# A decoder step on one core: output projection, norm, routing, experts and combining as one stage, and a group norm without a reciprocal per tile

**Profile.** One profiled execution on the slowest core, in us unless ns is written; L12 is line 12 of the kernel. 1 busy time (PEld: TensorE's weight loads), 2 busy tenths in 40 slices (PEclk: granted clock), 3 DMA queues, 4 the chain that ended last, 5 costly groups with the idle time before them and its releaser, 6 DMA issues. The chain is left out here.

```text
span 2677.1 us, 40791 instructions
## 1 busy us (share of the span) xinstructions
PE 2178.6 (81%) x16260; PEld 1433.2 (54%) x16260; DVE 949.9 (35%) x1992; ACT 540.6 (20%) x1169; POOL 561.6 (21%) x571
## 2 busy tenths in 40 slices
PE   4999889957549999494778997699999786499994
PEld 3778789836523333384766665354544475233333
DVE  4436367572312122203223664333433413121223
ACT  1321123210101111000103553233343201011110
POOL 0014123210033332100002332433330000333322
PEclk7999999968769999696687998799999886699996
DMA  2232210012539996224110001545264525399962
GB/s 66 67 99 63 101 71 27 12 36 63 188 111 376 378 374 242 100 63 121 40 36 7 1 2 40 188 143 172 95 216 143 178 63 183 116 377 371 376 246 100
DMA packets 183220, 378.20 MB, mean 141 GB/s; under 512 B 51717, under 2 KB 115749, under 8 KB 157038
## 3 DMA queue, kind: packets, MB, share of 16 engines
q1 hardware_dynamic: 137118, 320.50, 32.9%
q0 software_dynamic: 38656, 50.83, 5.8%
q10 hardware_dynamic: 7264, 4.36, 0.6%
HBM read 467.78 MB, written 48.01 MB: 193 GB/s over the span
## 5 line engine op out<-in xcount | busy, mean ns | idle before, releaser
L1798 PE MATMUL banks<-slots,work 128*64 128x512 f32 x1536 | 343.4, 600 | 1.0 <-DMA slots<-in_moe_wup,overflow_weight_rows 0.9
L382 PE MATMUL banks<-slots,work 128*128 128x260 f32 x1152 | 260.5, 390 | 4.6 <-DMA work<-in_nsa_wo 1.4
L2783 PE MATMUL banks<-slots 128*128 128x508 f32 x512 | 242.8, 599 | 17.5 <-ACT slots L2877 17.5
L382 PEld LDWEIGHTS banks<-slots,work 128*128 128x128 f32 x1152 | 223.5, 194 | 41.2 <-issue 5.7
L1798 PEld LDWEIGHTS banks<-slots,work 128*64 128x64 f32 x1536 | 106.3, 138 | 204.4 <-issue 202.1
L2877 DVE COPY slots<-banks 64x256 f32<-64x256 f32 x256 | 108.0, 422 | 209.9 <-PE banks L2723 207.3
L1824 PE MATMUL banks<-slots,work 128*64 128x512 f32 x768 | 175.3, 598 | 3.6 <-DVE work L1876 3.6
L2694 POOL DMA_INDIRECT slots<-in_cache_kv,work x128 | 129.6, 1012 | 219.1 <-PE banks L2723 168.0
L580 PE MATMUL banks<-slots,work 128*128 128x260 f32 x768 | 173.8, 385 | 0.0
L580 PEld LDWEIGHTS banks<-slots,work 128*128 128x128 f32 x768 | 144.5, 190 | 28.0 <-issue 6.6
L2877 ACT COPY slots<-banks 64x256 f32<-64x256 f32 x256 | 93.9, 367 | 230.2 <-PE banks L2723 228.0
(11 more groups left out here) (454 smaller groups left out, 3310.1 us busy)
## 6 DMA issues: line engine op xcount, KB each, us to landing
slots<-in_moe_wgate SPq DMA_DIRECT2D x32, 2048.0 KB
slots<-in_moe_wup SPq DMA_DIRECT2D x32, 2048.0 KB
slots<-in_moe_wdown SPq DMA_DIRECT2D x32, 2048.0 KB
slots<-in_cache_kv SPq DMA_DIRECT2D x128, 256.0 KB, 3.1
slots<-expert_result_rows SPq DMA_DIRECT2D x8, 1024.0 KB, 9.5
slots<-o_sample_win SPq DMA_DIRECT2D x8, 1024.0 KB, 14.3
o_sample_win<-in_cache_win SPq DMA_DIRECT2D x1, 8176.0 KB
work<-in_w_kv SPq DMA_DIRECT2D x12, 512.0 KB, 4.0
```

The costliest lines, as they stand in the source:

```text
L382: last = nc.tensor.matmul(c.pair[u][0:out_rows, s, :], ring[u][:, k, :], x[:, k, HALF * s:HALF * s + HALF], start=(k == 0), stop=(k == kt ...
L1798: last = mm(c.bank[v][SEAT * j:SEAT * j + SEAT, :], xt[v][:, k, SEAT * j:SEAT * j + SEAT], weights.gate_up_of[2 * s + j][:, k], start=(k = ...
L2783: last = mm(H[v][:, 0:KVH * NCMP_S], s.w1[:, v, j, :], s.xt[v][:, :, j % 8, j // 8:j // 8 + NCMP_S], start=(j == 0), stop=(j == 15))
```

**Starting point.**

| what, in the profiled execution | time |
|---|---|
| profiled execution, its own time; its span | 2678.84 us; 2677.1 us |
| group norm's last tiles: start of one tile's reciprocal to that of the next | 600.93 to 607.92 us |
| layer 0: warm-up of the projection; first projection matmul; last add to the residual ends | 615.55; 620.18; 677.40 us |
| layer 0: norm's first square; norm's last product ends | 677.70; 696.05 us |
| layer 0: first router load issued; first router matmul; logits moved | 696.31; 708.38; 726.34 us |
| layer 0: choices complete; seats complete; first list DMA; first gather of tokens | 736.07; 749.25; 750.18; 773.60 us |
| layer 0: last scatter of results; first load of results issued | 1076.18; 1086.65 us |
| layer 1: warm-up of the projection; first gather of tokens | 2154.32; 2313.09 us |

**Computes.**

```python
# rwkv7_mixer, after the recurrence (16 heads of 64)
mean = jnp.mean(o, axis=-1, keepdims=True)
var = jnp.mean(jnp.square(o - mean), axis=-1, keepdims=True)
o = ((o - mean) * lax.rsqrt(var + RW_GN_EPS)).reshape(B, T, D) * gn_w + gn_b
o = o + bonus.reshape(B, T, D)
return (o * g) @ w_o, s_T
...
h = h + y                                    # y: the mixer's output projection
h = h + hmoe(rmsnorm(h, ln_ffn[layer]), ...)
...
# hmoe: a group of 8 experts by argmax of x @ w_rg + b_rg, its two best by x @ w_re + b_re
w_top = p_g[:, None] * top_p / jnp.sum(top_p, axis=-1, keepdims=True)
hid = silu(x @ w_gate[e]) * (x @ w_up[e])
y = y + c * (hid @ w_down[e])                # c: the token's weight for expert e
```

**Patch.**

`rwkv_finish` now holds the store of the state as well. TensorE multiplies by a centring matrix instead of summing for the mean, and the eight tiles' variances go into one PSUM tile of 16 heads by 520 tokens, so that there are one square root and one reciprocal, of 16 partitions; eight matmuls spread the result over the features again. Per layer, projection, norm, routing, experts and combining are one stage. The sum of squares and the router's products are accumulated tile by tile between the projection's tiles, on the residual that is not yet normed; the norm's factor is multiplied into the logits, and into the experts' products through a fourth column of the lists. Token rows are turned, with the norm's gain, while VectorE makes the choices. The lists are made by ten matmuls of one-hot seats into PSUM in place of the DMAs. The first expert weights are issued behind the projection's own.

```diff
+def rwkv_finish(c):
...
+            sp.dma_start(c.flat(0), c.residual).then_inc(residual_in, 16)
+            sp.wait_ge(state_moved, 2)
+            sp.dma_start(io["o_prompt_wkv"][0, 0].rearrange("h i j -> i h j"),
...
+                        pe.wait_ge(gated_ready, k - 1)
+                    for s in range(2):
+                        last = nc.tensor.matmul(c.pair[k % 2][:, s, :], centre, o[:, k, HALF * s:HALF * s + HALF],
...
+                    j = k - 1
+                    pe.wait_ge(squared, j + 1)
+                    for s in range(2):
+                        last = nc.tensor.matmul(c.pair[2][0:NH, s, :], head_rows[:, 14 - 2 * j:30 - 2 * j],
+                                                squares[j % 2][:, HALF * s:HALF * s + HALF],
+                                                start=(j == 0), stop=(j == KT - 1))
...
+            pe.wait_ge(inverted, 1)
+            for k in range(KT):
...
+                for s in range(2):
+                    last = nc.tensor.matmul(c.pair[k % 2][:, s, :], spread[:, P * k:P * k + P],
+                                            deviation[:, HALF * s:HALF * s + HALF], start=True, stop=True)
...
+            for k in range(KT):
+                nc.scalar.activation(bonus[:, k, :], bonus[:, k, :], ACT.Identity, bias=c.vec("lnb", k)).then_inc(shifted, 1)
...
+                nc.scalar.activation(halves(squares[k % 2]), c.pair[k % 2], ACT.Square).then_inc(squared, 1)
+            act.wait_ge(bounded, 1)
+            nc.scalar.activation(deviation, deviation, ACT.Sqrt).then_inc(rooted, 1)
...
+            for k in range(KT):
+                dve.wait_ge(squared, k + 1)
+                nc.vector.tensor_tensor(halves(gated[:, k, :]), c.pair[k % 2], halves(g[:, k, :]),
+                                        ALU.mult).then_inc(gated_ready, 1)
...
+            nc.vector.tensor_scalar(halves(deviation), c.pair[2][0:NH], 1.0 / HD, GN_EPS, ALU.mult,
+                                    ALU.add).then_inc(bounded, 1)
+            dve.wait_ge(rooted, 1)
+            nc.vector.reciprocal(deviation, deviation).then_inc(inverted, 1)
+            for k in range(KT):
+                dve.wait_ge(spread_full, k + 1)
+                nc.vector.scalar_tensor_tensor(halves(out[:, k, :]), halves(gated[:, k, :]), c.vec("lnw", k),
+                                               c.pair[k % 2], ALU.mult, ALU.mult).then_inc(spread_taken, 1)
+                dve.wait_ge(bonus_ready, k + 1)
+                dve.drain()
+                nc.vector.tensor_tensor(out[:, k, :], out[:, k, :], bonus[:, k, :], ALU.add)
...
+def mixture(c, layer, src, out_weight):
...
+            for m in range(2):
+                sp.dma_start(ring[m], wv[:, :, P * m:P * m + P]).then_inc(ready[m], 16)
+            sp.dma_start(router[:, :, 0:NG], io["moe_wrg"][layer].rearrange("(k p) n -> p k n", p=P)).then_inc(router_in, 16)
+            sp.dma_start(router[:, :, NG:NL], io["moe_wre"][layer].rearrange("(k p) n -> p k n", p=P)).then_inc(router_in, 16)
+            sp.dma_start(bias[:, 0:NG], io["moe_brg"][layer:layer + 1, :]).then_inc(router_in, 16)
+            sp.dma_start(bias[:, NG:NL], io["moe_bre"][layer:layer + 1, :]).then_inc(router_in, 16)
...
+            for m in range(4, KT):
+                sp.wait_ge(projected, m - 3)
+                sp.dma_start(ring[m % 4], wv[:, :, P * m:P * m + P]).then_inc(ready[m % 4], 16)
+            weights.load_gate_up(sp, 0)
+            weights.load_down(sp, 0)
+            sp.wait_ge(projected, KT)
+            weights.load_gate_up(sp, 1)
+            weights.load_down(sp, 1)
...
+            for v in range(2):
+                sp.wait_ge(scattered[v], 16 * PAIRS // 2)
+            for n in range(NTILE):
+                m = P if n < TT else NB
+                pairs_of = c.expert_rows[2 * P * n:2 * P * n + 2 * m].rearrange("(p a) e -> p a e", a=2)
+                sp.dma_start(result_rows[0:m, n], pairs_of).then_inc(result_in[n], 16)
...
+            pool.wait_ge(projected, KT)
...
             pool.wait_ge(cleared, 1)
+            pool.wait_ge(lists_ready, 1)
+            pool.wait_ge(rows_stored, 32)
...
+            def tile(m):
+                pe.wait_ge(ready[m % 4], 16 * (m // 4 + 1))
+                if m >= 2:
+                    pe.wait_ge(added, m - 1)
+                for k in range(KT):
+                    for s in range(2):
+                        last = mm(c.pair[m % 2][:, s, :], ring[m % 4][:, k, :], src[:, k, HALF * s:HALF * s + HALF],
+                                  start=(k == 0), stop=(k == KT - 1))
+                last.then_inc(projected, 1)
+            def sums(m):
+                pe.wait_ge(added, m + 1)
+                if m == 0:
+                    pe.wait_ge(prepared, 1)
+                for s in range(2):
+                    mm(c.pair[2][0:64, s, :], wr[:, m, :], h[:, m, HALF * s:HALF * s + HALF],
+                       start=(m == 0), stop=(m == KT - 1), skip_group_check=True)
+                pe.wait_ge(squared, m + 1)
+                for s in range(2):
+                    last = mm(c.pair[2][64:96, s, :], c.ones[:, 0:32], squares[m % 2][:, HALF * s:HALF * s + HALF],
+                              start=(m == 0), stop=(m == KT - 1), skip_group_check=True)
+                last.then_inc(logits if m == KT - 1 else summed, 1)
+            warm_up(c, c.bank[7], 7)
+            pe.wait_ge(router_in, 64)
+            mm(c.bank[6][:, 0:NL], c.ones[0:1, :], bias, start=True, stop=True).then_inc(bias_full, 1)
+            for m in range(KT):
+                tile(m)
+                if m >= 1:
+                    sums(m - 1)
+            sums(KT - 1)
+            pe.wait_ge(logits_out, 1)
+            for n in range(NTILE):
+                m = P if n < TT else NB
...
+                last = tr(c.bank[2][0:m, 96 * n:96 * n + 96], sums_sb[:, P * n:P * n + m], c.ident[0:96, 0:96])
+            last.then_inc(turned_sums, 1)
+            for m in range(KT):
+                if m >= 2:
+                    pe.wait_ge(rows_moved, m - 1)
+                for n in range(TT):
+                    last = mm(c.bank[6 + m % 2][:, P * n:P * n + P], h[:, m, P * n:P * n + P], diagonal[:, m, :],
+                              start=True, stop=True)
+                last.then_inc(rows_turned, 1)
+            for k in range(KT):
+                last = mm(c.bank[k // 4][0:NB, P * (k % 4):P * (k % 4) + P], h[:, k, TP:NT], diagonal[:, k, :],
+                          start=True, stop=True)
+            last.then_inc(rows_turned, 1)
+            pe.wait_ge(chosen, 1)
+            for n in range(NTILE):
+                last = mm(c.bank[4][:, 0:E], c.ones, both[:, n, :], start=(n == 0), stop=(n == NTILE - 1))
...
+            for x in range(2 * NTILE):
+                m = P if x % NTILE < TT else NB
+                pe.wait_ge(seats_ready, x + 1)
+                last = mm(c.bank[5][:, 0:4 * PAIRS], place_for[0:m, x, :], value_for[0:m, x].rearrange("p w j -> p (w j)"),
+                          start=(x == 0), stop=(x == 2 * NTILE - 1))
+            last.then_inc(listed, 1)
...
+                nc.scalar.copy(into, c.bank[6 + m % 2].rearrange("s (n x l) -> s n l x", n=TT, l=8)).then_inc(rows_moved, 1)
...
+                nc.scalar.activation(squares[m % 2], h[:, m, :], ACT.Square).then_inc(squared, 1)
...
+            act.wait_ge(logits, 1)
+            nc.scalar.copy(halves(sums_sb), c.pair[2][0:96]).then_inc(logits_out, 1)
+            act.wait_ge(means, 1)
...
+            act.wait_ge(differences, 1)
+            nc.scalar.activation(gexp, gkey, ACT.Exp).then_inc(exps, 1)
+            for m in range(KT):
+                move_rows(m)
+            act.wait_ge(rows_turned, KT + 1)
+            into = rows[0:NB, TT].rearrange("s (l k x) -> s l k x", l=8, x=16)
+            for a in range(2):
+                nc.scalar.copy(into[:, :, 4 * a:4 * a + 4, :],
+                               c.bank[a][0:NB, :].rearrange("s (k x l) -> s l k x", k=4, l=8)).then_inc(rows_moved, 1)
+            act.wait_ge(rows_moved, KT + 2)
...
+            act.dma_start(c.token_rows[0:TP].rearrange("(n p) e -> p n e", p=P), rows[:, 0:TT]).then_inc(rows_stored, 16)
+            act.dma_start(c.token_rows[TP:NT], rows[0:NB, TT]).then_inc(rows_stored, 16)
...
+            for m in range(KT):
+                dve.wait_ge(projected, m + 1)
+                tt(halves(h[:, m, :]), halves(h[:, m, :]), c.pair[m % 2], ALU.add).then_inc(added, 1)
...
+            dve.drain()
+            ts(rstd, R[:, :, 64:65], 1.0 / D, EPS, ALU.mult, ALU.add).then_inc(means, 1)
+            dve.wait_ge(roots, 1)
+            nc.vector.reciprocal(rstd, rstd)
...
+            dve.drain().then_inc(chosen, 1)
+            for n in range(1, NTILE):
+                tt(earlier[:, n, :], earlier[:, n - 1, :], both[:, n - 1, :], ALU.add)
+                dve.drain()
+            dve.drain().then_inc(earlier_ready, 1)
...
+            for w in range(4):
```

(196 more changed lines are left out.)

418 lines of the change are left out of this document (131 added, 287 removed).

**Predicted.** The prediction saw a chain of short stages with no engine full where the change acts; savings of 34 (group norm), 98 (both layers to the gather) and 3 us (barriers) took 2672.8 to about 2538; it gave 2540 us, between 2505 and 2585.

**Outcome.** Faster: a run takes 4.1% less time than it did.

The changed kernel takes 2558.89 us (median of four runs, 2551.31 to 2561.76), against 2668.3 us of the kernel before beside it: a ratio of 0.959, 95% interval 0.9545 to 0.9635, which is 97 to 121 us. The two profiled spans, 2677.1 and 2558.3 us, lie 118.8 us apart; the profiled execution of the kernel before was, with 2678.84 us, slower than each of its four timed ones, so stretches add up to more than the medians show.

What follows compares the result with a forecast made beforehand.

Steps and rivals of the forecast that it cites:

- The experts' stretch: First gather to last scatter in each layer: stays bound by TensorE and unchanged.
- The group norm: Recurrence's end to the projection's warm-up: 39 us with one reciprocal left, 34 less than before.
- interleaved sums: Sums of squares and router products between the projection's tiles: 9 us per layer.
- the forecast 109: Each layer's way from the projection's warm-up to the first gather: some 109 us, saving 49 us per layer.
- start: Warm-up and router loads ahead of each layer's projection: about 9 us.
- projection: Each layer's projection between warm-up and first gather: 56.4 us, taken from earlier trace rows.
- a slow first tile: First tile on each layer's way from warm-up to gather: 3 us extra.
- turning the sums: Turning the sums and the norm's factor, ahead of the choices: 6 us per layer.
- choices: The routing choices of each layer, after the sums are turned: 9 us.
- seats and lists up to the gather: Seats, one-hot tables and lists on VectorE, after the choices: about 17 us per layer.
- The strongest way to a slower kernel: Both layers: half-clock projections, 56 us more each; row store and gathers queued, 35 each; 2720 us; slower by over 1%: 0.02.
- The barrier saved behind the experts: One barrier fewer behind each layer's experts: worth about 1.5 us per layer.

**Why the prediction was right, and where its sum was too high.**

The prediction was 2540 us (2505 to 2585), and the kernel took 2558.89 us: the mechanism held, and the gain was sized at 135 us where the medians show 109 (97 to 121) and the two profiled runs 118.8.

**The main cause.** The kernel became faster because its chain of short stages lost links: waits, repeated serial steps and round trips through DRAM. TensorE has nearly the same work, 2178.6 us busy before and 2169.7 after. VectorE's fell most, from 949.9 to 915.3 us, and 33.5 us of that stand in the group norm, where VectorE was itself the chain (56.39 to 22.90 us). Of the 118.8 us, the group norm gave 30.0 (71.37 to 41.37 us from the state's transposes to the warm-up of the projection), and the way from that warm-up to the first gather of tokens 42.3 in layer 0 and 43.7 in layer 1. The experts' stretch stayed at 302.6 and 302.7 us, as forecast; TensorE is busy for 291.4 of 304 us there before (771 to 1075 us) and for 291.3 of 303 after (700 to 1003 us).

**The group norm** was forecast 34 us shorter (73 to 39) and became 30.0 shorter (71.4 to 41.4). With the old loop alone put back, and the state's store beside it, the stretch took 63.96 us: the old loop, with its eight reciprocals of 3.40 us in a serial chain, was worth 22.6 us, and the separate store, by the traces, the other 7.4. The forecast's 6.99 us per tile of the old loop is only the step between the last two reciprocals; the five before it lie 7.59 us apart. The sum did not use it.

**Norm and router** are the largest link. From the end of the projection's matmuls to finished logits the kernel before took 49.8 us: 19.5 for the norm, 12.3 of waiting for the router's weights and tables, and 17.8 for its products at half clock (0.50) behind that idle stretch. Now 7.7 us remain there; the projection starts 3.4 us later and runs 15.3 us longer, 12.1 of them for the sums of six tiles that stand between its own. That saves 23.4 us in layer 0. Moving all sums behind the projection changed the way to the gather by -1.2 and -0.2 us, so interleaving as such gains nothing. The router's old products, set right behind the projection, cost only 2.2 and 2.9 us more than the new ones; so it was mainly the wait and the half clock that made them dear, and not their form. The separate norm was not put back by itself; its share is read from the two traces.

**The lists** are the second link. From complete choices to the gather the kernel before took 37.5 us and the changed one takes 19.2. With ten indirect DMAs and the load back in place of the ten matmuls, this part took 29.3 us, so 10.1 of the 18.3 us saved are the DMAs' (the forecast had them vanish from the chain, and they did). The other 8.2 us are a shorter way to the seats and the buffers cleared ahead of time, as far as the traces show; they were not tried by themselves. In that run the whole way to the gather grew by 16.1 and 15.0 us, because the blanking of the lists, 0.05 MB in 16-byte rows, also held up the router's weights by 5.3 and 4.2 us. That was not in the prediction.

**The step that was mis-sized** is the term "interleaved sums 9 us" per layer. No working stands with it; 9 us are 1.1 us per tile, and a tile has two float32 products, the router's and the sum of squares, that take 1.0 us each. So one tile's sums take 2.0 us and a layer's 16.1. This is most of why the way to the gather takes 115.7 us in layer 0 in place of the forecast 109. The other terms were close: start 8.0 for 9, projection 56.4 as forecast, a slow first tile with the seams between products 3.3 for 3, turning the sums 3.6 for 6, choices 9.1 for 9, and seats and lists up to the gather 19.2 for 17. That some errors offset each other is luck; that the two ways to the gather and the group norm carry the gain is not.

**The strongest way to a slower kernel**, TensorE at half clock through both projections with the gathers queued behind early weight loads (2720 us), did not occur. Its 56 us are an estimate from the 56.37 us of the earlier trace rows; no row stands behind its 35 us. The granted clock was 0.97 through projection and sums of layer 0 and 0.98 in layer 1 (2088 to 2159 us), with the waits in place. Traffic of row store and expert weights ended by about 688 us, and the gather at 699.92 waited for VectorE.

**The barrier saved behind the experts** was priced at 1.5 us per layer, an estimate for which no row is named, and gave 1.9 and 0.6. It was no plain barrier: from the last scatter to the first result load 10.5 us became 2.1, but 6.5 of that came back at the layer's end. With GpSimd's drain left out at that end, the gap there fell from 6.81 to 0.40 us. One more meeting of all engines, set ahead of the first gather, cost only 0.9 and 0.6 us, with drains of 0.05 us, so fewer meetings as such are not the gain; what an engine still has to finish when they meet can be.

**What to carry to other kernels.**

Read a stage-by-stage kernel as a chain and ask of each link what it waits for: here idle stretches, an operation that took 3.39 us on 16 partitions and 3.40 on 128, repeated eight times in series, and round trips through DRAM were worth 109 us, at nearly the same work of TensorE. Price an interleaved product by the time between two of its neighbours in the trace, and count every product. A product that stands behind an idle stretch may be dear for its place alone, as the router's was here (15.3 us behind 23 idle us, 10.8 right behind the projection): move it next to dense work before its form is changed.

**What the runs showed of the hardware that was not expected.**

- At the end of the changed kernel's block per layer, in which GpSimd had started the indirect DMAs of the experts, all engines stood for 6.8 us, though no DMA moved anything any more (0 packets from 1022.7 to 1031 us); without GpSimd's drain at that place the gap was 0.40 us in both layers. The drain took 12.29 and 11.79 us there, of which 6.5 us fell behind the last add of VectorE, and it went on for 7.9 us after GpSimd's last add in both layers. It is not the same length in every such block: in the kernel before, the routing's block had started ten indirect DMAs and a load, and its drain took 0.97 us in both layers; that of the experts' block took 7.90 us in both. What sets the length stays open. In the run with the cut ahead of the first gather, where GpSimd had only cleared buffers, the drain took 0.05 us and the cut cost under 1 us.
- VectorE's reciprocal of 520 columns took 3.39 us on 16 partitions and 3.40 us on 128.
- In the run with the router's old products right behind the projection, the granted clock fell from 1.00 to 0.50 within 10.8 us in which TensorE shows as busy throughout; its work there was loads of 128 columns with 36 columns moving. Why it fell was not tried.
